# Four value tiles at once in the first block, and the key panels after them from whole weight units

## The chip, the cores and the metric

The kernel runs on the 8 cores of one Trainium2 chip, one program for all, with no exchange between the cores. A core has TensorE (matmuls and the transposes that go through them), VectorE, ScalarE, GpSimd and SyncE, each with its own instruction stream that it works off in order, and they wait for one another on semaphores. TensorE writes into PSUM, which here is an array `ps` of 8 banks of 512 float32 per partition. The time is the device time in microseconds of the slowest core.

## The reference, cut to what matters

One decoder layer in float32: a mixer (pooling and an mLSTM with a matrix memory), cross-attention into 256 memory tokens, and a SwiGLU FFN, each between two RMS norms. The change lies in the first part of the mixer:

```python
h = rmsnorm(x, g_mix_pre[l])                 # x is 2048 x 1024
proj = h @ w_in[l]
qk = jax.nn.silu(causal_depthwise_conv(proj[..., OFF_Q:OFF_V], conv_qk[l]))
k = qk[..., MLSTM_WIDTH:].reshape(B, S, H, dh)                 # 4 heads of 128
v = proj[..., OFF_V:OFF_O].reshape(B, S, H, dh)                # 4 heads of 128
gates = proj[..., OFF_GATE:] + b_gate[l]                       # 4 input, 4 forget gates
hm = mlstm_heads(q, k, v, gates[..., :H], gates[..., H:])      # state over all tokens
```

Each core makes 256 tokens of the output; for the state of its mLSTM it needs keys, values and gates of all tokens before its own.

## The kernel before, in words

**Blocks.** A core runs over four blocks of 512 tokens. Per block TensorE makes 4 value tiles (`values(b, i)`: 128 tokens by 512 value columns and 8 gate columns, in two neighbouring banks) and 4 key panels (`keys(b, h)`: 128 key channels of head h by 512 tokens, in one bank). Every product runs over 8 slices of the model dimension (`k`) and in three matmuls, since each operand is kept as a rounded high part and a low part: a value tile is 8 x 3 x 2 = 48 matmuls of 256 or 264 columns, a key panel 8 x 3 = 24 of 512. The blocks are followed by the core's own queries, the attention and the FFN, untouched here.

**The stream of units.** Inputs and weights arrive in units of 128 x 1024 in an order written out by hand (`STREAM`). SyncE copies unit n into `raw[n % 4]` as soon as the unit four places before it has been split. ScalarE writes the high part (L913, L915), VectorE the low part (L1248, L1252); `advance(to)` brings either engine up to unit `to`. A unit of x is also squared on ScalarE (`square`, L926), and the squares are added on VectorE (L1265, L1272). In the first block the units are, four times over, `w_v`, `x`, `w_k`; there `w_k` j holds k-slices 2j and 2j+1 of all four heads, cut out of the four panels by a strided copy. Then come x4 to x7, units 12 to 15, which are block 1's tokens.

**The first block** (`first_panels`, L443). TensorE takes one group of units after the other: for each, two value tiles (0 and 1) and three key panels (0 to 2) grow by two k-slices. All eight banks are used: 2 and 3, 4 and 5 for the value tiles, 0, 1 and 6 for the panels, 7 for the sums of squares. Value tiles 2 and 3 and panel 3 follow from the units that are there by then.

**What hangs on it.** `sum_squares` turns the added squares into one number per token (L513); ScalarE (`guess`) and VectorE (`newton`) make the norm scale `rs` of it; `keep_values` (ScalarE, L962, L968) scales a value tile out of PSUM and its gates into `gates`; `spread_rs` (TensorE, L525) and `spread_out` (ScalarE, L949) lay `rs` out along the tokens in `rs_rows`. `key_panel(b, h)` on VectorE copies a panel out of PSUM times `rs_rows` (L1387, which raises `k_out`), and convolves it (L1374, L1376); `silu_panel` follows on ScalarE (L976). `log_gates` (VectorE, L1320 to L1327) and, in its middle, `soft_gates` (ScalarE, L1012, L1013) make the log gates; `weigh`, `decay_weights`, `turn_gates` and `turn_columns` make the decay weights of them. `keys(b, h)` waits until the panel two before it has left its bank (`k_out`). The order of all this is the order in which each engine's code calls it; no scheduler moves anything.

Of the kernel before, what the change touches and what calls it, by code (L numbers as in the profile page):

```python
# [13 lines left out]
ACT = mybir.ActivationFunctionType  # L14
# [5 lines left out]
P = 128  # L20
SEQ = 2048
D = 1024
# [26 lines left out]
RAW = 4  # L49
# [21 lines left out]
        + [(name, j) for name in ("wq", "wv", "wo") for j in range(KT)] + ffn_order())  # L71
STREAM = []
for kk in range(4):
    STREAM += [("w_v", kk), ("x", kk), ("w_k", kk)]
STREAM += [("x", j) for j in range(4, 16)] + [("mem", 0), ("mem", 1)]
POST_AT = len(STREAM)
STREAM += POST
# [55 lines left out]
def program(nc, t):  # L133
    with ExitStack() as es:
# [151 lines left out]
        H_BANK = (M0, 4), (2, 4)  # L286
        MK_BANK = M0, M1, 2, 3
        WQ_BANK = M0, M1, 2, 3
        v_bank = lambda n: VB + 2 * (n % 2)
        k_bank = lambda n: M0 if n == 2 else KB + n % 2  # L290
        ss_bank = lambda n: (M1, KB, M0, M0, M0)[n]

        def parts(n):

            name, j = STREAM[n]
            data = raw[:, n % RAW, 0:width(n)]
            if name == "w_k":
                at = slice(2 * j * P, 2 * (j + 1) * P)
                return data.rearrange("p (h n) -> p h n", h=HEADS), [w_slots[:, :, low, at] for low in range(2)]
            return data, [slot(slot_of(n), low)[:, 0:width(n)] for low in range(2)]  # L300
        RX_BANK = 0, M0
        half_of = lambda a: slice(a * BANK, (a + 1) * BANK)
# [9 lines left out]
        @block.sync  # L312
        def _(sp):

            for n in range(2):
                name, j = STREAM[n]
                sp.dma_start(raw[:, n, 0:width(n) // 2], t[name][j][:, 0:width(n) // 2]).then_inc(ld_first[n], 16)
            for n in range(2):
                name, j = STREAM[n]
                sp.dma_start(raw[:, n, width(n) // 2:width(n)], t[name][j][:, width(n) // 2:]).then_inc(ld[n], 16)  # L320
            for n in range(2, len(STREAM)):
                name, j = STREAM[n]
                if n >= RAW:

                    sp.wait_ge(*split_done(n - RAW))
                    if STREAM[n - RAW] in SQUARED:
                        sp.wait_ge(squared, SQUARED.index(STREAM[n - RAW]) + 1)
                at = slice(2 * j * P, 2 * (j + 1) * P)
                source = t[name][:, :, at].rearrange("h p n -> p h n") if name == "w_k" else t[name][j]
                sp.dma_start(parts(n)[0], source).then_inc(ld[n % RAW], 16)  # L330
            for n in range(2 * TT):
                sp.wait_ge(out_ready, n + 1)
                at = half_of(n % 2)
                sp.dma_start(t["out"][n // 2, :, at], normed_out[n // 2][:, at]).then_inc(stored, 16)
            sp.wait_ge(stored, 32 * TT)
# [73 lines left out]
        def _(pe):  # L409
# [30 lines left out]
            def panel_w(s, k):  # L440
                return [slot(s, low)[:, k * P:(k + 1) * P] for low in range(2)]

            def first_panels():  # L443

                for kk in range(4):
                    for k in (2 * kk, 2 * kk + 1):
                        pe.wait_ge(first_lo, 2) if k == 0 else ready(AT["x", kk])
                        for i in range(2):
                            ins = value_step(0, i, k)
                            if k == KT - 1:  # L450
                                ins.then_inc(v_done, 1)
                    ready(AT["w_k", kk])
                    if kk == 3:
                        sum_squares(0)
                    for k in (2 * kk, 2 * kk + 1):
                        for h in range(3):
                            ins = three(ps[:, k_bank(h)], panel_w(K_SLOT + h, k),
                                        [xcols(0, k, low, 0, BLK) for low in range(2)], k == 0, k == KT - 1)
                            if k == KT - 1:
                                ins.then_inc(k_done, 1)  # L460

            def keys(b, h):

                n = HEADS * b + h
                pe.wait_ge(k_out, n - 1)
                if b and h < 2:

                    pe.wait_ge(kn_ready, BT * b - 1 + h)
                for k in range(KT):
                    if b and h == HEADS - 1 and k == KT // 2:  # L470
                        sum_squares(b + 1)
                    ins = three(ps[:, k_bank(n)], panel_w(K_SLOT + h, k),
                                [xcols(b, k, low, 0, BLK) for low in range(2)], k == 0, k == KT - 1)
                ins.then_inc(k_done, 1)
# [31 lines left out]
            def sum_squares(n):  # L506

                pe.wait_ge(summed, n + 1)
                if n > 1:

                    pe.wait_ge(arg_ready, n)
                for i in range(BT if n < BLOCKS else 2):
                    ins = nc.tensor.matmul(ps[:, ss_bank(n), i:i + 1], square_space[:, 0, i * P:(i + 1) * P], ones[:],  # L513
                                           start=True, stop=True)
                ins.then_inc(ss_done, 1)

            def spread_rs(n):

                pe.wait_ge(rs_ready, n + 1)
                if n:  # L520

                    pe.wait_ge(arg_ready, n)
                for i in range(BT if n < BLOCKS else 2):
                    col = rs[:, BT * n + i:BT * n + i + 1] if n < BLOCKS else m_rs[:, i:i + 1]
                    ins = nc.tensor.matmul(ps[:, M1, i * P:(i + 1) * P], col.to_broadcast([P, P]), ident[:],  # L525
                                           start=True, stop=True)
                ins.then_inc(rs_spread, 1)

            def turn_gates(b):

                pe.wait_ge(gates_ready, b + 1)

                pe.wait_ge(rs_out, b + 1)
                if b:
                    pe.wait_ge(state_ready, b)
                else:
                    pe.wait_ge(k_out, 3)
                for i in range(BT):
                    nc.tensor.transpose(ps[0:HEADS, M0, i * P:(i + 1) * P], gate_sets[:, b % 2, i, 0:HEADS], ident[:])
                    ins = nc.tensor.transpose(ps[0:HEADS, M1, i * P:(i + 1) * P], soft[:, i], ident[:])  # L540
                ins.then_inc(rows_turned, 1)
# [19 lines left out]


            pe.wait_ge(consts, 7)
            first_panels()
            spread_rs(0)
            values(0, 2)
            values(0, 3)
            keys(0, 3)
            for b in range(1, BLOCKS):
                values(b, 0)  # L570
                if b > 1:
                    spread_rs(b)
                    turn_columns(b - 1)
                values(b, 1)
                if b == 1:
                    turn_gates(0)
                values(b, 2)
                if b == 1:
                    spread_rs(1)
# [320 lines left out]
        def _(act):  # L900
# [37 lines left out]

            def guess(n):
                act.wait_ge(ss_done, n + 1)  # L940
                m = BT if n < BLOCKS else 2
                rsqrt_start(nc, own, rs_y0[:, 0:m], ps[:, ss_bank(n), 0:m], 1.0 / D, EPS).then_inc(rs_guess, 1)

            def spread_out(n):
                act.wait_ge(rs_spread, n + 1)
# [43 lines left out]
            act.wait_ge(ld_small, 16)  # L989
            first_units()  # L990
            square(1)
            advance(12)
            guess(0)
            keep_values(0, 0)
            spread_out(0)
            keep_values(0, 1)
            advance(13)
            act.preload_act_table(ACT.Silu)
            silu_panel(0)
            advance(14)  # L1000
            keep_values(0, 2)
            advance(15)
            silu_panel(1)
            advance(16)
            keep_values(0, 3)
            act.preload_act_table_set(LOG_EXP)
            advance(17)
            guess(1)

            def soft_gates(b):  # L1010
                act.wait_ge(mag_ready, b + 1)
# [7 lines left out]
                nc.scalar.activation(arg[:, 0:size], arg[:, 0:size], ACT.Exp, bias=neg_m[:]).then_inc(weights_ready, 1)  # L1019

            soft_gates(0)
            keep_values(1, 0)
            act.preload_act_table(ACT.Silu)
            silu_panel(2)
            silu_panel(3)
            act.preload_act_table_set(LOG_EXP)
            keep_values(1, 1)
            advance(18)
            decay_weights(0)
            keep_values(1, 2)  # L1030
            spread_out(1)
            advance(19)
# [204 lines left out]
        def _(dve):  # L1237
# [49 lines left out]
            def newton(n):  # L1287
                dve.wait_ge(rs_guess, n + 1)
                m = BT if n < BLOCKS else 2
                to = rs[:, BT * n:BT * n + m] if n < BLOCKS else m_rs[:]  # L1290
                rsqrt_end(nc, own, to, rs_y0[:, 0:m], ps[:, ss_bank(n), 0:m], rs_tmp[:, 0:m], 1.0 / D, EPS).then_inc(rs_ready, 1)

            def weigh_keys(b, i):
                n = BT * b + i
# [96 lines left out]
                convolve(n, HEADS + h, BLK)  # L1391

            first_units()
            advance(12)
            newton(0)
            dve.wait_ge(consts, 7)
            key_panel(0, 0)
            advance(13)
            key_panel(0, 1)
            advance(16)  # L1400
            key_panel(0, 2)
            newton(1)
            log_gates(0)
            key_panel(0, 3)
            advance(17)
            weigh(0)
            for b in range(1, BLOCKS):
                if b > 1:
                    advance(block_target(b, 0))
# [394 lines left out]
```

## Time and profile before

| | us |
|---|---|
| median of 3 runs (lowest, highest) | 606.78 (604.51, 607.44) |
| the profiled execution | 606.65 |
| its span, slowest core (fastest core) | 604.8 (600.3) |
| TensorE busy in that span | 586.3 (97%) |
| VectorE busy | 422.6 (70%) |
| ScalarE busy | 297.4 (49%) |

The profiled execution took 606.65 us on the device, 1.8 us more than the span from the first to the last instruction of its slowest core, and lies 0.13 us under the median. The chain of waits that ends last is TensorE for 90% of the span. TensorE's granted clock is full in nearly the whole span (a mean of 0.997 to 0.999 of full speed on each core).

### The profile page before, as it was taken

Reading aid. Unit: us, or ns where it says so; the run is one execution under the profiler, and the core shown is the slowest. Engines: PE = TensorE matmul, PEld = TensorE weight load, DVE = VectorE, ACT = ScalarE, POOL = GpSimd, SP = SyncE. Lnnn points to the kernel's source line nnn. Section 1 sums busy time; section 2 is a strip of 40 time slices with the busy share of each in tenths; the row PEclk is TensorE's granted clock in tenths of the full one; section 3 lists DMA queues with packets and bytes.
Section 4 is the critical chain, followed back from the end, with each engine's and each line's share of the span. In section 5 each row is a group of like instructions: output and inputs, shape, how many; then the busy total and the mean of one; then the engine's idle time right before and its main releaser. Section 6 shows DMA issues by size and latency. Waiting matters only on the chain.

```text
span 604.8 us, 9882 instructions; the slowest of 8 cores (600.3 to 604.8 us)
## 1 busy us (share of the span) xinstructions
PE 586.3 (97%) x3924; PEld 536.6 (89%) x3924; DVE 422.6 (70%) x711; ACT 297.4 (49%) x502; POOL 8.1 (1%) x24
## 2 busy tenths in 40 slices
PE   3999999999999999999999999999999999999995
PEld 3899998899899888979889988878999999999994
DVE  2839967926763599988799786778666556665665
ACT  4729552355253344447465564557444444434343
POOL 1000000000000001000000000000000000000000
PEclk9999999999999999999999999999999999999999
DMA  7732120012012103529646634623666565556411
GB/s 206 229 126 89 55 103 36 2 56 83 1 36 70 36 35 122 173 77 280 235 164 215 215 127 155 190 90 135 212 212 198 184 190 194 175 186 197 175 70 69
DMA packets 24588, 81.71 MB, mean 135 GB/s; under 512 B 2720, under 2 KB 4768, under 8 KB 24544
## 3 DMA queue, kind: packets, MB, share of 16 engines
q1 hardware_dynamic: 23136, 76.59, 38.6%
q0 software_dynamic: 1264, 4.46, 2.3%
q8 instruction: 31, 0.51, 0.3%
q14 instruction: 13, 0.11, 0.1%
q10 hardware_dynamic: 144, 0.05, 0.0%
HBM read 80.04 MB, written 1.05 MB: 134 GB/s over the span
## 4 chain that ended last, share of the span: by engine, by line
PE 90%; DVE 6%; DMA 2%; ACT 1%; issue 1%; SPq 0%; DVEq 0%; ACTq 0%
PE ps L416 23%; PE ps L418 22%; PE ps L417 22%; PE ps L427 8%; PE ps L428 7%; PE ps L502 2%; DMA raw<-in_w_k 2%; DVE conv L1376 1%; PE ps L488 1%; PE ps L525 1%; DVE v_slots L1252 1%; DVE w_slots L1252 1%; PE ps L848 1%; PE ps L513 1%; PE ps L729 1%
## 5 line engine op out<-in xcount | busy, mean ns | idle before, releaser
L1252 DVE TENSOR_TENSOR w_slots<-raw,w_slots 128x1024 fp32r<-128x1024 f32 x58 | 69.5, 1221 | 25.7 <-ACT w_slots L915 25.5
L1252 DVE TENSOR_TENSOR v_slots<-raw,v_slots 128x1024 fp32r<-128x1024 f32 (+1 forms) x59 | 70.7, 1223 | 23.6 <-ACT v_slots L915 23.4
L915 ACT ACTIVATE w_slots<-raw 128x1024 fp32r<-128x1024 f32 x58 | 59.2, 1047 | 6.0 <-DMA raw<-in_wq 3.0
L416 PE MATMUL ps<-turned,w_slots 128*128 128x256 f32 x216 | 61.2, 283 | 0.9 <-DVE turned L1631 0.9
L915 ACT ACTIVATE v_slots<-raw 128x1024 fp32r<-128x1024 f32 (+1 forms) x59 | 60.2, 1051 | 2.6 <-DMA raw<-in_w_v 1.4
L418 PE MATMUL ps<-turned,w_slots 128*128 128x256 f32 x216 | 61.1, 283 | 0.0
L417 PE MATMUL ps<-turned,w_slots 128*128 128x256 f32 x216 | 61.1, 283 | 0.0
L417 PE MATMUL ps<-turned,v_slots 128*128 128x256 f32 x200 | 56.0, 280 | 0.0
L418 PE MATMUL ps<-turned,v_slots 128*128 128x256 f32 x200 | 56.0, 280 | 0.0
L416 PE MATMUL ps<-turned,v_slots 128*128 128x256 f32 x200 | 55.9, 280 | 0.0
L427 PE MATMUL ps<-v_slots,late_slots 128*128 128x264 f32 x192 | 47.0, 287 | 0.0
L428 PE MATMUL ps<-v_slots,late_slots 128*128 128x256 f32 x192 | 46.5, 281 | 0.0
L416 PEld LDWEIGHTS ps<-turned,w_slots 128*128 128x128 f32 x216 | 41.4, 192 | 1.6 <-issue 1.1
L417 PEld LDWEIGHTS ps<-turned,w_slots 128*128 128x128 f32 x216 | 41.4, 192 | 0.4
L418 PEld LDWEIGHTS ps<-turned,w_slots 128*128 128x128 f32 x216 | 41.4, 192 | 0.0
L417 PEld LDWEIGHTS ps<-turned,v_slots 128*128 128x128 f32 x200 | 37.6, 188 | 0.4
L416 PEld LDWEIGHTS ps<-turned,v_slots 128*128 128x128 f32 x200 | 37.6, 188 | 0.4
L418 PEld LDWEIGHTS ps<-turned,v_slots 128*128 128x128 f32 x200 | 37.9, 190 | 0.0
L1376 DVE SCALAR_TENSOR_TENSOR conv<-u,columns,conv 128x512 f32<-128x512 f32 x48 | 36.1, 752 | 1.7
L427 PEld LDWEIGHTS ps<-v_slots,late_slots 128*128 128x128 f32 x192 | 36.2, 188 | 0.3 <-issue 0.3
L428 PEld LDWEIGHTS ps<-v_slots,late_slots 128*128 128x128 f32 x192 | 36.2, 188 | 0.0
L416 PE MATMUL ps<-late_slots,w_slots 128*128 128x512 f32 (+1 forms) x96 | 35.4, 369 | 0.0
(326 smaller groups left out, 1535.4 us busy)
## 6 DMA issues: line engine op xcount, KB each, us to landing
raw<-in_w_gate SPq DMA_DIRECT2D x22, 512.0 KB, 3.2
raw<-in_w_up SPq DMA_DIRECT2D x22, 512.0 KB, 4.5
raw<-in_w_down SPq DMA_DIRECT2D x22, 512.0 KB, 4.0
raw<-in_x SPq DMA_DIRECT2D x15, 512.0 KB, 3.9
raw<-in_wk SPq DMA_DIRECT2D x8, 512.0 KB, 3.6
raw<-in_w_out SPq DMA_DIRECT2D x8, 512.0 KB, 5.5
raw<-in_wq SPq DMA_DIRECT2D x8, 512.0 KB, 4.2
raw<-in_wv SPq DMA_DIRECT2D x8, 512.0 KB, 4.2
```

Source lines behind the costliest of these rows:

```text
L416: nc.tensor.matmul(out, w[0], x[0], start=start, stop=False)
L417: nc.tensor.matmul(out, w[0], x[1], start=False, stop=False)
L418: return nc.tensor.matmul(out, w[1], x[0], start=False, stop=stop)
L427: nc.tensor.matmul(ps[:, bank, 0:VA], x[xl], w[wl][:, 0:VA], start=begin, stop=end)
L428: ins = nc.tensor.matmul(ps[:, bank + 1, 0:VW - VA], x[xl], w[wl][:, VA:VW], start=begin, stop=end)
L488: ins = nc.tensor.transpose(ps[:, bank, h * P:(h + 1) * P], k_t[:, h, i * P:(i + 1) * P], ident[:])
L502: ins = nc.tensor.matmul(out, kn[:, i % 2, h], vn[:, v_slot(n), h], start=i == 0 and h % 2 == 0, stop=i == tiles - 1 and h % 2 == 1)
L513: ins = nc.tensor.matmul(ps[:, ss_bank(n), i:i + 1], square_space[:, 0, i * P:(i + 1) * P], ones[:], start=True, stop=True)
L525: ins = nc.tensor.matmul(ps[:, M1, i * P:(i + 1) * P], col.to_broadcast([P, P]), ident[:], start=True, stop=True)
L915: ins = nc.scalar.activation(hi, data, ACT.Copy)
L1252: ins = nc.vector.tensor_tensor(lo, data, hi.bitcast(F32), ALU.subtract)
L1376: ins = nc.vector.scalar_tensor_tensor(to, tap(c), taps[:, panel, c:c + 1], to, ALU.mult, ALU.add)
```

## The change

The units of the first block come as four pairs `w_v`, `x`, and then four whole units of `w_k`, each now one head's panel over all eight k-slices, copied without a stride. TensorE lets all four value tiles of block 0 grow together (`first_values`), in eight banks: 0 and 1, 6 and 7, 2 and 3, 4 and 5. Then come `keys(0, 0)` to `keys(0, 3)` in banks 0 and 1 in turn; panels 0 and 1 wait for value tile 0 to have left these banks, panels 2 and 3 for the panel two before. The sums of squares of block 0 go into the last four columns of bank 1, beside value tile 0. `spread_rs(0)` stands in the middle of the first key panel, `turn_gates(0)` one value tile earlier.

On ScalarE and VectorE the calls around them are set in a new order: the gates' chain (`soft_gates(0)`, `log_gates(0)`) stands before the first key panel, and x4 and x5 (units 12 and 13) are split between, x6 after panel 0 and x7 after panel 1.

```diff
-    STREAM += [("w_v", kk), ("x", kk), ("w_k", kk)]
+    STREAM += [("w_v", kk), ("x", kk)]
+STREAM += [("w_k", j) for j in range(4)]
...
-        v_bank = lambda n: VB + 2 * (n % 2)
-        k_bank = lambda n: M0 if n == 2 else KB + n % 2
-        ss_bank = lambda n: (M1, KB, M0, M0, M0)[n]
+        v_bank = lambda n: (KB, M0, VB, VB + 2)[n] if n < BT else VB + 2 * (n % 2)
+        k_bank = lambda n: KB + n % 2
+        ss_bank = lambda n: (KB + 1, KB, M0, M0, M0)[n]
+        ss_at = lambda n: BANK - BT if n == 0 else 0
...
+            def first_values():
+
+                for k in range(KT - 2):
+                    pe.wait_ge(first_lo, 2) if k == 0 else ready(AT["x", k // 2])
+                    for i in range(BT):
+                        value_step(0, i, k)
+                ready(AT["x", 3])
+                for i in range(BT):
+                    value_step(0, i, KT - 2)
+                    if i == 0:
                         sum_squares(0)
+                    value_step(0, i, KT - 1).then_inc(v_done, 1)
...
             def keys(b, h):
 
                 n = HEADS * b + h
-                pe.wait_ge(k_out, n - 1)
+                if n < 2:
+
+                    pe.wait_ge(v_out, 1)
+                else:
+                    pe.wait_ge(k_out, n - 1)
+                if b == 0:
+                    ready(AT["w_k", h])
...
                 for k in range(KT):
                     if b and h == HEADS - 1 and k == KT // 2:
                         sum_squares(b + 1)
+                    if n == 0 and k == KT // 2:
+                        spread_rs(0)
...
@@ ScalarE @@
             square(1)
-            advance(12)
+            advance(10)
             guess(0)
             keep_values(0, 0)
+            advance(11)
+            keep_values(0, 1)
+            advance(12)
+            keep_values(0, 2)
+            keep_values(0, 3)
             spread_out(0)
-            keep_values(0, 1)
-            advance(13)
-            act.preload_act_table(ACT.Silu)
-            silu_panel(0)
             advance(14)
-            keep_values(0, 2)
-            advance(15)
-            silu_panel(1)
-            advance(16)
-            keep_values(0, 3)
-            act.preload_act_table_set(LOG_EXP)
-            advance(17)
-            guess(1)
...
             soft_gates(0)
+            act.preload_act_table(ACT.Silu)
+            silu_panel(0)
+            advance(15)
+            silu_panel(1)
+            advance(16)
+            act.preload_act_table_set(LOG_EXP)
+            advance(17)
+            guess(1)
             keep_values(1, 0)
...
@@ VectorE @@
             first_units()
+            advance(10)
+            newton(0)
             advance(12)
-            newton(0)
             dve.wait_ge(consts, 7)
+            log_gates(0)
+            advance(14)
             key_panel(0, 0)
-            advance(13)
+            advance(15)
             key_panel(0, 1)
             advance(16)
             key_panel(0, 2)
+            key_panel(0, 3)
             newton(1)
-            log_gates(0)
-            key_panel(0, 3)
+            weigh(0)
             advance(17)
-            weigh(0)
```

How it stands on the engines. ScalarE, from the spreading of block 0's scales on, before (late_slots are the units of x4 to x7, mag is soft_gates, k_t is silu_panel):

```order
L949 ACTIVATE rs_rows<-ps 128x512 [waits rs_spread]
L962 ACTIVATE vn<-ps,rs 128x2x128 [waits rs_ready,v_done]
L962 ACTIVATE vn<-ps,rs 128x2x128
L968 ACTIVATE gates<-ps,rs 128x8
L913 ACTIVATE late_slots<-raw,columns 128x512 [waits ld0]
L913 ACTIVATE late_slots<-raw,columns 128x512
L926 ACTIVATE square_space<-raw 128x1024 [waits ss_done]
L998 ACT_TABLE_LOAD
L976 ACTIVATE k_t<-conv 128x512 [waits conv_done]
```

And now:

```order
L955 ACTIVATE rs_rows<-ps 128x512 [waits rs_spread]
L915 ACTIVATE late_slots<-raw,columns 128x512 [waits ld0]
L915 ACTIVATE late_slots<-raw,columns 128x512
L928 ACTIVATE square_space<-raw 128x1024 [waits ss_done]
L915 ACTIVATE late_slots<-raw,columns 128x512 [waits ld1]
L915 ACTIVATE late_slots<-raw,columns 128x512
L928 ACTIVATE square_space<-raw 128x1024
L1011 ACTIVATE mag<-mag 128x16 [waits mag_ready]
L1012 ACTIVATE mag<-mag 128x16 [waits act_own]
L1021 ACT_TABLE_LOAD
L982 ACTIVATE k_t<-conv 128x512 [waits conv_done]
```

Two units of x and then the soft gates now stand between the spreading and the first Silu; the soft gates stood after x8 before. VectorE, up to the first key panel's copy out of PSUM (u), before:

```order
L122 TENSOR_TENSOR rs<-rs_tmp,rs_y 128x4 [waits dve_own]
L1386 COPY u<-tails 128x3 [waits rs_out,k_done,consts]
L1387 TENSOR_TENSOR u<-ps,rs_rows 128x512 [waits dve_own]
```

And now:

```order
L1334 SCALAR_TENSOR_TENSOR soft<-gates,mag 128x16 [waits softplus,dve_own]
L1335 TENSOR_TENSOR soft<-soft,columns 128x16 [waits dve_own]
L1255 SCALAR_TENSOR_TENSOR late_slots<-raw,columns,late_slots 128x512 [waits hi_ready] x4
L1272 TENSOR_TENSOR square_space<-square_space 128x1024 [waits squared]
L1394 COPY u<-tails 128x3 [waits rs_out,k_done,dve_own]
L1395 TENSOR_TENSOR u<-ps,rs_rows 128x512 [waits dve_own]
```

The copy of panel 0 moved behind the second half of log_gates, which waits for ScalarE's soft gates, and behind the low parts of x4 and x5.

## Rows read from the trace of the kernel before

**Rows 1.** The cores: span, mean granted TensorE clock.
```profile
core 2: 604.8 us, clock 0.998
...
core 5: 602.5 us, clock 0.999
core 6: 602.3 us, clock 0.999
```

**Rows 2.** TensorE's waits in the whole span: total, times, longest.
```profile
PE ps L427 <- DVE x_slots L1284: 7.9, 2, 6.9
PE ps L416 <- DVE w_slots L1252: 1.9, 1, 1.9
```

**Rows 3.** Busy time by stretch: window, length, then each engine's busy us.
```profile
100.00:200.00 100.00, 100.00 (x692) 92.39 (x692) 59.50 (x125) 40.49 (x74) 0.66 (x1) 1.00 0.11 38
```

**Rows 4.** Timeline of TensorE on core 6: start, length, what, idle before.
```profile
9.18 0.56 PE L427 MATMUL ps<-v_slots,x_slots 128*128 128x264 f32 x1 [9.18 <-DVE x_slots L1284]
...
14.30 0.31 PE L428 MATMUL ps<-v_slots,x_slots 128*128 128x256 f32 x1
14.45 0.39 PE L416 MATMUL ps<-x_slots,w_slots 128*128 128x512 f32 x1
```

**Rows 5.** Timeline of TensorE on core 2, the slowest.
```profile
15.66 0.79 PE L416 MATMUL ps<-x_slots,w_slots 128*128 128x512 f32 x1 [1.89 <-DVE w_slots L1252]
...
18.81 0.55 PE L417 MATMUL ps<-x_slots,w_slots 128*128 128x512 f32 x1
...
21.51 0.28 PE L427 MATMUL ps<-v_slots,x_slots 128*128 128x264 f32 x1
...
24.40 0.39 PE L416 MATMUL ps<-x_slots,w_slots 128*128 128x512 f32 x1
...
28.52 0.28 PE L427 MATMUL ps<-v_slots,spare_slots 128*128 128x264 f32 x1
```

**Rows 6.** Chain that ended last: sum_squares(0) and spread_rs(0).
```profile
38.53 0.79 PE ps L513 x8
...
43.54 0.89 PE ps L525 x8
```

**Rows 7.** Timeline of ScalarE, core 2.
```profile
15.84 1.34 ACT L913 ACTIVATE x_slots<-raw,columns 128x512 fp32r<-128x512 f32 x2 [0.21 <-DMA raw<-in_x]
...
18.03 1.04 ACT L915 ACTIVATE w_slots<-raw 128x1024 fp32r<-128x1024 f32 x1
...
44.47 0.60 ACT L949 ACTIVATE rs_rows<-ps 128x512 f32<-128x512 f32 x1 [2.62 <-PE ps L525]
...
49.43 0.63 ACT L976 ACTIVATE k_t<-conv 128x512 f32<-128x512 f32 x1
49.97 1.32 ACT L913 ACTIVATE late_slots<-raw,columns 128x512 fp32r<-128x512 f32 x2
...
68.24 0.21 ACT L1012 ACTIVATE mag<-mag 128x16 f32<-128x16 f32 x1 [1.65 <-DVE mag L1322]
```

**Rows 8.** Timeline of VectorE, core 2.
```profile
17.21 1.41 DVE L1248 SCALAR_TENSOR_TENSOR x_slots<-raw,columns,x_slots 128x512 fp32r<-128x512 f32 x2 [0.30 <-ACT x_slots L913]
...
24.09 1.41 DVE L1248 SCALAR_TENSOR_TENSOR spare_slots<-raw,columns,spare_slots 128x512 fp32r<-128x512 f32 x2 [1.91 <-ACT spare_slots L913]
...
26.67 1.23 DVE L1252 TENSOR_TENSOR w_slots<-raw,w_slots 128x1024 fp32r<-128x1024 f32 x1
...
45.20 0.17 DVE L1386 COPY u<-tails 128x3 f32<-128x3 f32 x1 [4.45 <-ACT rs_rows L949]
45.40 0.69 DVE L1387 TENSOR_TENSOR u<-ps,rs_rows 128x512 f32<-128x512 f32 x1
...
49.22 1.41 DVE L1248 SCALAR_TENSOR_TENSOR late_slots<-raw,columns,late_slots 128x512 fp32r<-128x512 f32 x2
...
68.81 0.18 DVE L1326 SCALAR_TENSOR_TENSOR soft<-gates,mag 128x16 f32<-128x16 f32 x1 [0.30 <-ACT mag L1013]
...
69.11 0.16 DVE L1386 COPY u<-tails 128x3 f32<-128x3 f32 x1
```

More of the change, by code:

```diff
@@ L296, in parts @@
             data = raw[:, n % RAW, 0:width(n)]
-            if name == "w_k":
-                at = slice(2 * j * P, 2 * (j + 1) * P)
-                return data.rearrange("p (h n) -> p h n", h=HEADS), [w_slots[:, :, low, at] for low in range(2)]
             return data, [slot(slot_of(n), low)[:, 0:width(n)] for low in range(2)]
@@ L327, in _ @@
                         sp.wait_ge(squared, SQUARED.index(STREAM[n - RAW]) + 1)
-                at = slice(2 * j * P, 2 * (j + 1) * P)
-                source = t[name][:, :, at].rearrange("h p n -> p h n") if name == "w_k" else t[name][j]
-                sp.dma_start(parts(n)[0], source).then_inc(ld[n % RAW], 16)
+                sp.dma_start(parts(n)[0], t[name][j]).then_inc(ld[n % RAW], 16)
             for n in range(2 * TT):
@@ L441, in panel_w @@
                 return [slot(s, low)[:, k * P:(k + 1) * P] for low in range(2)]
[L443 to L453, printed above, removed]
-                        sum_squares(0)
[L455 to L460, printed above, removed]
+            def first_values():
[7 more added lines that the diff above has]
+                    if i == 0:
+                        sum_squares(0)
+                    value_step(0, i, KT - 1).then_inc(v_done, 1)
             def keys(b, h):
                 n = HEADS * b + h
-                pe.wait_ge(k_out, n - 1)
+                if n < 2:
[4 more added lines that the diff above has]
+                    ready(AT["w_k", h])
                 if b and h < 2:
@@ L508, in sum_squares @@
                 pe.wait_ge(summed, n + 1)
+                if n == 1:
+                    pe.wait_ge(k_out, 3)
                 if n > 1:
@@ L512, in sum_squares @@
                 for i in range(BT if n < BLOCKS else 2):
-                    ins = nc.tensor.matmul(ps[:, ss_bank(n), i:i + 1], square_space[:, 0, i * P:(i + 1) * P], ones[:],
-                                           start=True, stop=True)
+                    at = ss_at(n) + i
+                    ins = nc.tensor.matmul(ps[:, ss_bank(n), at:at + 1], square_space[:, 0, i * P:(i + 1) * P], ones[:],
+                                           start=n > 0, stop=n > 0)
                 ins.then_inc(ss_done, 1)
@@ L522, in spread_rs @@
                     pe.wait_ge(arg_ready, n)
+                else:
+                    pe.wait_ge(v_out, 2)
                 for i in range(BT if n < BLOCKS else 2):
@@ L535, in turn_gates @@
                     pe.wait_ge(state_ready, b)
-                else:
-                    pe.wait_ge(k_out, 3)
                 for i in range(BT):
@@ L563, in _ @@
             pe.wait_ge(consts, 7)
[L564 to L568, printed above, removed]
+            first_values()
+            for h in range(HEADS):
+                keys(0, h)
             for b in range(1, BLOCKS):
@@ L573, in _ @@
                     turn_columns(b - 1)
-                values(b, 1)
                 if b == 1:
                     turn_gates(0)
+                values(b, 1)
                 values(b, 2)
@@ L940, in guess @@
                 act.wait_ge(ss_done, n + 1)
+                if n == 0:
+                    act.wait_ge(v_done, 1)
                 m = BT if n < BLOCKS else 2
-                rsqrt_start(nc, own, rs_y0[:, 0:m], ps[:, ss_bank(n), 0:m], 1.0 / D, EPS).then_inc(rs_guess, 1)
+                ss = ps[:, ss_bank(n), ss_at(n):ss_at(n) + m]
+                rsqrt_start(nc, own, rs_y0[:, 0:m], ss, 1.0 / D, EPS).then_inc(rs_guess, 1)
             def spread_out(n):
@@ L1027, in _ @@
             keep_values(1, 1)
+            decay_weights(0)
             advance(18)
-            decay_weights(0)
             keep_values(1, 2)
@@ L1290, in newton @@
                 to = rs[:, BT * n:BT * n + m] if n < BLOCKS else m_rs[:]
-                rsqrt_end(nc, own, to, rs_y0[:, 0:m], ps[:, ss_bank(n), 0:m], rs_tmp[:, 0:m], 1.0 / D, EPS).then_inc(rs_ready, 1)
+                ss = ps[:, ss_bank(n), ss_at(n):ss_at(n) + m]
+                rsqrt_end(nc, own, to, rs_y0[:, 0:m], ss, rs_tmp[:, 0:m], 1.0 / D, EPS).then_inc(rs_ready, 1)
             def weigh_keys(b, i):
```

## The prediction

> **What bounds the kernel now.** I read the list of cores first. The span is set by core 2, 604.8 us, while cores 5 and 6 needed 602.5 and 602.3 [rows 1]; so a few microseconds happen on some cores only. The reader is to see next, in TensorE's waits, that core 2 waited twice for x at the very start (6.9 and 1.0 us) and once 1.9 us for the first `w_k` unit, and nowhere else for as much as 1 us [rows 2]. The table by stretch shows TensorE busy for 100.00 of the 100 us after that, VectorE for 59.5 [rows 3]. So whatever TensorE loses in the first block is lost to the end, and what it saves there is saved.
>
> The timelines of TensorE then show two kinds of loss at the start. Core 6 begins at 9.18 and goes on without a gap; its first 24 value matmuls end where the first key matmul starts, 14.45 [rows 4]. At full clock 24 value matmuls took 24.40 - 21.51 = 2.89 us, 0.120 each, and 18 key matmuls 28.52 - 24.40 = 4.12 us, 0.229 each [rows 5]. Core 6 thus lost 5.27 - 2.89 = 2.4 us at half clock, and nothing else. Core 2 had the two gaps, and still worked at half clock in the keys that began at 15.66, up to the one at 18.81 [rows 5]. Its loss is 2.9 us of gaps and the half-clock work around them.
>
> **The change, part by part.** The matmuls are the same in number and shape: 192 of values, 96 of keys, one `sum_squares` of 0.79 and one `spread_rs` of 0.89 us [rows 6] in block 0. Banks and code order cost nothing in themselves.
>
> *The supply at the start.* Two units (`w_v`, `x`) now feed 48 value matmuls, 5.8 us at full clock, where three units fed 24 value and 18 key matmuls, 2.9 + 4.1 = 7.0 us. ScalarE needs 2.19 us for a unit of x with its square (15.84 to 18.03) and about 1.04 for a weight unit [rows 7], VectorE 2.58 (24.09 to 26.67) and 1.23 [rows 8]: 3.8 us for a pair at most. The pair is hidden. Only x1 can be late, since 48 matmuls from 6.94 at the earliest cover less than the copy takes: in the trace x1's low part is done 2.8 us after ScalarE begins it (15.84, then VectorE 17.21 and 1.41 more) [rows 7, 8]. In the new order x1 travels one place earlier, so I let ScalarE begin it between 13.3 and 14.6, and it is ready at 16.1 to 17.4 on core 2, where TensorE could take it at about 15.1 (24 matmuls in 5.3 us at half clock as on core 6, 24 more in 2.9). Core 2 keeps a gap of 0.9 to 2.2 us instead of 2.9, and gains some 1.5 us of half-clock work: 2 to 4 us in all. On the cores without gaps nothing is gained, and these, at 602.5 us, are then the slowest.
>
> *The key panels.* Let V be the time when the values of block 0 end and `keys(0, 0)` begins. `keep_values(0, 0)` costs no wait: tile 0 is done 36 matmuls, 4.3 us, before V, and the guess, `newton` and the copy take some 2.5 us. TensorE alone would end `keys(0, 0)` with the spreading in it at V + 24 x 0.229 + 0.89 = V + 6.4, `keys(0, 1)` at V + 11.9, and all four at V + 22.9.
>
> Now the other engines, in the order of their code. The spreading begins after 12 key matmuls, V + 2.75, and ends at V + 3.64. ScalarE's copy takes 0.6 [rows 7]: V + 4.2. Then come x4 and x5, 2 x 2.19: V + 8.6. The soft gates, until VectorE goes on behind them, take 68.81 - 68.24 = 0.57 [rows 7, 8]: V + 9.2. VectorE has long been standing in the middle of `log_gates(0)`; it needs 0.30 more (68.81 to 69.11) and then splits x4 (1.33) and x5 with the addition (2.58) [rows 8]: V + 13.4. Only then does it copy panel 0 out, 0.2 + 0.69 (45.20 to 46.09) [rows 8]: `k_out` rises at V + 14.3. `keys(0, 2)`, which takes over panel 0's bank, wanted it at V + 11.9. This is a new wait of 2.4 us. Queued behind it are all later matmuls.
>
> The second turn: from the start of one key panel on VectorE it takes 4.02 to the end of the convolution (45.20 to 49.22), 0.54 for Silu (49.43 to 49.97), 1.37 until x6's high part is there for VectorE (15.84 to 17.21), and 2.58 for the low part and the addition [rows 7, 8]: 8.5 us for one round, while TensorE needs 5.5 for a panel. So `keys(0, 3)` waits 3.0 us for panel 1. The third: after panel 1 the same path to x7's low part is 4.02 + 0.54 + 1.37 + 1.41 = 7.3 us, V + 13.4 + 8.5 + 7.3 = V + 29.2. `values(1, 0)` needs x7; TensorE would be there at V + 11.9 + 2.4 + 5.5 + 3.0 + 5.5 = V + 28.3, and waits 0.9. The three together are 6.3 us, which is V + 29.2 against V + 22.9.
>
> *What comes after.* The copy of panel 2 raises the `k_out` that the new wait in `sum_squares(1)` asks for at about V + 32.1, as TensorE gets there (29.2 + 24 x 0.120); I take 0 to 0.3 us. `newton(1)` ends some 4.0 + 4.0 + 1.0 us after the start of panel 2's copy at V + 31.2, V + 40.2, and `keep_values(1, 0)` at V + 41.2, while `values(1, 2)` wants the bank at about V + 42.4: hidden by 1.2 us. From there on every call stands as before, with TensorE full [rows 3], so the 6.3 us reach the end.
>
> *Moves at no cost.* `turn_gates(0)` one tile earlier: its inputs are there since V + 9.5. `decay_weights` ahead of x9: hidden behind `values(1, 2)`. The whole `w_k` copies: the last is needed at V + 17, and its place in the stream is three units behind x3.
>
> **The sum.** On a core without gaps, 602.5 + 6.3 = 608.8 us of span. Core 2: 604.8 - (2 to 4) + 6.3 = 607.1 to 609.1. The profiled execution lay 1.8 us above its span: 610.6 us. It stands 0.13 us under the median, which I leave out. Against 606.78 that is +3.8 us, 0.6% slower.
>
> **The rivals.**
>
> *The key panels' path is hidden* (the opposite of the three waits). Then only the early gaps go, and the slowest core is one like core 5: 602.5 + 1.8 = 604.3, 0.4% faster, and not slower. The place is the first wait, `k_out` of panel 0; the point from which it decides is V + 11.9: the path of 14.3 us would have to be 2.4 us shorter, and each later round 3.0. For it speaks that VectorE has over 40% free time later [rows 3]; against it that every link stands in one order of code and has a duration from a row. 10%.
>
> *All cores begin earlier.* Core 2 began 2.2 us before core 6 [rows 2, 4]. If the whole copies that now follow the first halves let these land sooner everywhere, V falls by up to 2.2 us, half of it being 609.5 and all of it 608.4. Against it: the first four copies are the same and are issued first. 8%.
>
> *The clock falls in the new waits.* None of the rows has a gap of 2 us or more at full clock, so the price is bounded below by nothing and above by the work at half clock after a gap: from 15.66 to beyond 18.81, about 3.5 us, of which half, 1.7, is lost [rows 5], for each of the two larger waits. That gives 610.6 to 614.0, with one fall 612.3. The half clock of core 6's first matmuls came after an engine that had not worked at all. 8%. The Trainium skill says in "TensorE: Matmul & The Clock Gate", section "What's actually happening", that the throttled state is the default and that activity releases it; by that rule an idle engine goes back to half clock, and this rival would be the case.
>
> **How the numbers follow.** The forecast has 74%, with a range of its own of 609.3 to 611.9: the slowest core's early loss moves by about 1 us from run to run, as the runs of before do (604.51 to 607.44), and the path of 29.2 us may be off by 0.5. I say 610.6 us, and 608.3 to 613.0 as the range, which leaves out the hidden path and the two-fold fall of the clock. A measurement of this kernel can tell about 0.5% from no change, that is 603.7 and 609.8 us. Faster: 6%, the lower half of the hidden path. Same: 27%, the rest of it, most of the earlier start, and the lower fifth of the forecast. Slower: 67%.
>
> **What would show it.** In the waits of TensorE the line of the key matmuls has VectorE's copy of the key panel as releaser, twice, 2.4 and 3.0 us, and about 50 us into the span; then 0.9 us for the low part of x7 at the first value tile of block 1. VectorE has a gap of some 5.5 us before the second half of `log_gates(0)`, released by ScalarE. On core 2 the gap of 1.9 us before the keys is gone. From `values(1, 1)` on TensorE shows no new wait. All cores are longer than 606 us, and nearer to one another than before. I am wrong if `k_out` of panel 0 comes before `keys(0, 1)` has ended, or if a core starts its first matmul much under 7 us; also if value tiles wait for x2 or x3.

## The result, and the profile after

The changed kernel takes 611.38 us (median of 4 runs, 610.16 to 611.95), where before takes 605.85 (4 runs); the ratio is 1.0088, with a 95% interval of 1.0055 to 1.0120. It was forecast at 610.6 us, slower: 3.8 us above before, where 5.5 were measured. Measured again on another chip it took 611.25 us against 605.21, ratio 1.0101 (1.0087 to 1.0115). In a few executions, whatever the kernel, the cores of a die show a lower clock and the time is 639 to 679 us; medians and ratios leave these out.

| | before | after |
|---|---|---|
| profiled execution, us | 606.65 | 610.16 |
| its span, slowest core (fastest) | 604.8 (600.3) | 608.3 (606.3) |
| TensorE busy | 586.3 | 585.9 |
| VectorE busy | 422.6 | 422.7 |
| ScalarE busy | 297.4 | 297.3 |

No engine has more to do. The cores (name, span, mean granted clock), to be set beside [rows 1]:

```profile
core 0: 608.3 us, clock 0.996
core 1: 606.3 us, clock 0.996
core 2: 607.9 us, clock 0.993
...
core 5: 606.7 us, clock 0.996
core 6: 608.3 us, clock 0.995
```

They are closer together than before (2.0 us apart, not 4.5), all at a higher level, and each has a slightly lower mean clock. TensorE's waits on core 6 (what waited for what: total, times, longest), to be set beside [rows 2]:

```profile
PE ps L424 <- DVE x_slots L1291: 8.5, 1, 8.5
PE ps L413 <- DVE u L1395: 3.6, 2, 2.4
PE ps L413 <- DVE turned L1641: 0.9, 1, 0.9
PE ps L424 <- DVE late_slots L1255: 0.9, 1, 0.9
```

L413 is a key matmul and L1395 VectorE's copy of a key panel out of its bank: twice TensorE waits for that, 2.4 and 1.2 us, and once 0.9 us for the low part of x7 (L1255, `late_slots`). The wait for `turned` was there before, also with 0.9 us. Nothing waits for x1, x2 or x3 any more. Six more cores have the same three waits. Core 0 alone differs: its second is 2.8 us, and it has none for x7:

```profile
PE ps L413 <- DVE u L1395: 5.2, 2, 2.8
```

TensorE's timeline around the waits, core 6 again (start, length, what, idle before):

```profile
36.99 1.05 PE L531 MATMUL ps<-ident,rs 128*128 128x128 f32 x8
...
48.64 0.50 PE L413 MATMUL ps<-x_slots,w_slots 128*128 128x512 f32 x1 [2.40 <-DVE u L1395]
...
49.99 0.63 PE L415 MATMUL ps<-x_slots,w_slots 128*128 128x512 f32 x1
50.41 0.63 PE L413 MATMUL ps<-x_slots,w_slots 128*128 128x512 f32 x1
...
57.20 0.50 PE L413 MATMUL ps<-x_slots,w_slots 128*128 128x512 f32 x1 [1.17 <-DVE u L1395]
...
63.79 0.36 PE L424 MATMUL ps<-v_slots,late_slots 128*128 128x264 f32 x1 [0.86 <-DVE late_slots L1255]
63.99 0.28 PE L425 MATMUL ps<-v_slots,late_slots 128*128 128x256 f32 x1
...
66.75 0.95 PE L517 MATMUL ps<-ones,square_space 128*128 128x1 f32 x8
```

The two rows at 49.99 and 50.41 are 0.42 us apart, where key matmuls at full clock follow one another every 0.23 us: the clock had fallen behind the first wait. The table by stretch says so too (window, length, busy us of TensorE, its weight load, VectorE, ScalarE, GpSimd, then the granted clock):

```profile
46.00:49.60 3.60, 1.20 (x6) 0.82 (x5) 3.43 (x7) 0.00 (x0) 0.00 (x0) 1.00 0.81 228
49.60:53.20 3.60, 3.60 (x11) 2.77 (x10) 2.01 (x3) 1.49 (x3) 0.00 (x0) 0.53 0.16 64
53.20:56.00 2.80, 2.80 (x12) 1.98 (x11) 2.33 (x3) 1.32 (x2) 0.00 (x0) 0.99 0.01 3
```

TensorE was idle for 2.4 us of the first stretch at a granted clock of 1.00; after work had gone on for about 1.2 us the clock stood at 1.2 GHz for some 3.4 us (0.47 of 3.6 us lost, at half clock). VectorE had stood waiting for ScalarE until 43.48, and was catching up while TensorE was idle, from 46.24 to 48.64:

```profile
43.48 0.18 DVE L1334 SCALAR_TENSOR_TENSOR soft<-gates,mag 128x16 f32<-128x16 f32 x1 [5.48 <-ACT mag L1012]
43.69 0.17 DVE L1335 TENSOR_TENSOR soft<-soft,columns 128x16 f32<-128x16 f32 x1
43.79 2.73 DVE L1255 SCALAR_TENSOR_TENSOR late_slots<-raw,columns,late_slots 128x512 fp32r<-128x512 f32 x4
46.44 1.22 DVE L1272 TENSOR_TENSOR square_space<-square_space 128x1024 f32<-128x1024 f32 x1
47.69 0.17 DVE L1394 COPY u<-tails 128x3 f32<-128x3 f32 x1
...
53.67 1.41 DVE L1255 SCALAR_TENSOR_TENSOR late_slots<-raw,columns,late_slots 128x512 fp32r<-128x512 f32 x2 [1.99 <-ACT late_slots L915]
...
56.25 0.17 DVE L1394 COPY u<-tails 128x3 f32<-128x3 f32 x1
...
62.23 1.42 DVE L1255 SCALAR_TENSOR_TENSOR late_slots<-raw,columns,late_slots 128x512 fp32r<-128x512 f32 x2 [2.00 <-ACT late_slots L915]
```

5.5 us in the middle of `log_gates(0)` behind ScalarE's soft gates, then x4 and x5, and only at 47.69 panel 0; then 2.0 us more behind Silu and x6's high part, and again 2.0 before x7's low part (62.23).

### The profile page after: what moved, and what is told of

Read it like the earlier page. It is cut to its first block, busy times and chain, and to the rows that moved or that the text cites. A ratio compares the mean times of both kernels' runs of the same rounds, so it can differ in the third digit from the quotient of the medians.

```text
span 608.3 us, 9884 instructions; the slowest of 8 cores (606.3 to 608.3 us)
## 1 busy us (share of the span) xinstructions
PE 585.9 (96%) x3924; PEld 535.6 (88%) x3924; DVE 422.7 (69%) x711; ACT 297.3 (49%) x502; POOL 8.1 (1%) x24
## 4 chain that ended last, share of the span: by engine, by line
PE 84%; DVE 10%; ACT 3%; DMA 2%; issue 1%; DVEq 0%; SPq 0%; ACTq 0%
PE ps L413 20%; PE ps L415 20%; PE ps L414 20%; PE ps L424 8%; PE ps L425 8%; PE ps L501 2%; DVE conv L1384 2%; DMA raw<-in_wv 1%; DVE v_slots L1259 1%; DMA raw<-in_x 1%; PE ps L487 1%; DVE late_slots L1255 1%; ACT late_slots L915 1%; PE ps L531 1%; DVE u L1395 1%
## 5 line engine op out<-in xcount | busy, mean ns | idle before, releaser
L413 PE MATMUL ps<-turned,w_slots 128*128 128x256 f32 x216 | 61.2, 283 | 0.9 <-DVE turned L1641 0.9
L413 PE MATMUL ps<-turned,v_slots 128*128 128x256 f32 x200 | 55.9, 280 | 0.0
L413 PEld LDWEIGHTS ps<-turned,w_slots 128*128 128x128 f32 x216 | 41.4, 192 | 1.6 <-issue 1.1
L982 ACT ACTIVATE k_t<-conv 128x512 f32<-128x512 f32 x16 | 10.0, 631 | 58.9 <-DVE conv L1384 58.9
L413 PEld LDWEIGHTS ps<-turned,v_slots 128*128 128x128 f32 x200 | 37.5, 188 | 0.5
```

The costliest lines, as they stand in the source:

```text
L413: nc.tensor.matmul(out, w[0], x[0], start=start, stop=False)
L982: nc.scalar.activation(k_t[:, h], conv[:, n % 2], ACT.Silu).then_inc(silu_done, 1)
```

## The experiments

The loss is read from one stretch of the traces, from the spreading of block 0's scales (L531, 36.99 above) to block 1's sum of squares (L517, 66.75): **29.8 us** on seven cores of the changed kernel's first profile, 30.3 on the eighth.

**e1: the key panels first.** Only the order of calls is changed.

```diff
 # ScalarE
             spread_out(0)
-            advance(14)
...
             soft_gates(0)
+            advance(14)
             act.preload_act_table(ACT.Silu)
             silu_panel(0)
-            advance(15)
+            advance(16)
             silu_panel(1)
-            advance(16)
 # VectorE
             log_gates(0)
-            advance(14)
+            advance(13)
             key_panel(0, 0)
-            advance(15)
+            advance(14)
             key_panel(0, 1)
             advance(16)
```

> Changed kernel with another order of the calls alone: on ScalarE the soft gates directly behind the spreading of the scales, then x4 and x5, and x7 ahead of the second Silu; on VectorE key panel 0 goes behind x4 only, panel 1 behind x5, x6 and x7 behind panel 1. Theory (the order on VectorE and ScalarE makes the three waits): counted from V, the start of the key panels, panel 0 leaves its bank at V+8.3 (wanted V+11.9), panel 1 at V+14.9 (wanted V+17.4), x7 is split at V+21.9 (wanted V+22.9): all three waits go, and with them the half-clock matmuls behind the first. 611.4 - 6.3 = 605 us, 604 to 606, at or a little under the kernel before. Rival (the new banks, or the values-first order itself, cost the time): it stays at 610 to 612 us.

Measured: 604.27 us (10 runs, 602.67 to 604.90), ratio to before 0.9972 (0.9956 to 0.9988). Its TensorE waits on core 7, the slowest:

```profile
PE ps L424 <- DVE x_slots L1290: 7.4, 1, 7.4
PE ps L413 <- DVE turned L1640: 0.9, 1, 0.9
PE ps L413 <- DVE late_slots L1693: 0.9, 1, 0.9
...
PE ps L424 <- DVE x_slots L1254: 0.3, 1, 0.3
```

No wait for a key panel is left. The 0.9 us for `late_slots` lie at 346 us, far behind the first block; core 6 of the changed kernel has 0.5 us there. L531 and L517 on core 7, and the first value matmul of block 1:

```profile
37.29 1.05 PE L531 MATMUL ps<-ident,rs 128*128 128x128 f32 x8
...
57.26 0.28 PE L424 MATMUL ps<-v_slots,late_slots 128*128 128x264 f32 x1
...
60.14 0.95 PE L517 MATMUL ps<-ones,square_space 128*128 128x1 f32 x8
```

The stretch is 60.14 - 37.29 = 22.85 us, and the same to 0.01 on all eight cores. So the changed kernel loses 29.76 - 22.85 = 6.9 us there (7.4 on the one core), and the difference of the times is 7.1. The banks and the values-first order cost none of the 7 us: the rival falls.

**e6: the same kernel once more**, with the changed kernel beside it.

> The kernel of e1 once more, with more rounds, since its gain over the kernel before is about 0.3%. 604 to 605 us, ratio 0.996 to 0.999. If e1's gain was chance, the interval takes in 1.

603.64 us (12 runs), ratio 0.9976 (0.9966 to 0.9986), a little under the 604 to 605 expected. This version is faster than the kernel before, by 0.24% (0.14 to 0.34), and than the changed one by 7.6 us.

**e5: the changed kernel again.**

> The changed kernel itself, on one chip with e6 to e8. In the traces its path from the spreading of the scales to block 1's sum of squares takes 29.8 us on seven cores and 30.3 on one, against 22.8 in e1: 7 us. If the whole of the time lies there, the changed kernel is 6.5 to 7.5 us slower than e6: 611 us against 604.3. If a part of the difference (611.4 against 604.3, taken in two jobs) was the chip's, it is under 6.

611.25 us, 7.6 us slower than e6 on the same chip, so the difference was not the chip's. In this profile two cores, the slowest among them, have waits of 2.4 and 2.8 us and a stretch of 30.3 us; the others have 2.4, 1.2 and 0.9 and 29.7 to 29.8.

**e7: VectorE's half of e1 alone**, on the changed kernel.

```diff
             log_gates(0)
-            advance(14)
+            advance(13)
             key_panel(0, 0)
-            advance(15)
+            advance(14)
             key_panel(0, 1)
```

> The changed kernel with only VectorE's calls moved as in e1 (panel 0 behind x4, panel 1 behind x5), ScalarE's order left as it is. Theory, counted from V: the soft gates still end at V+9.5, panel 0 leaves at V+11.8 (wanted V+11.9): the first wait goes. Panel 1 waits for x5 and then leaves at V+18.4, wanted V+17.4: a gap of 1.0. x7, still behind the second Silu on ScalarE, is split at V+25.4, wanted V+23.9: a gap of 1.5. Loss 2.5 us, if gaps of 1.0 and 1.5 us don't bring the clock down as the one of 2.4 did; 4.4 if they do. 607 or 609 us against 604.3 for e6. Rival (the order on ScalarE alone matters): as the changed kernel, 611.

606.94 us, ratio 1.0020 (1.0003 to 1.0036); 3.3 us slower than e6. The waits on core 1:

```profile
PE ps L424 <- DVE late_slots L1255: 1.5, 1, 1.5
PE ps L413 <- DVE u L1395: 0.9, 1, 0.9
```

The expected gaps were 1.5 and 1.0; the clock stayed up behind them. The stretch is 25.8 us, a loss of 3.0. So VectorE's calls, moved first, are worth 4.3 of the 7.6 us, and ScalarE's, moved after them, the other 3.3.

**e2: ScalarE's soft gates alone moved ahead of x4 and x5.**

```diff
             spread_out(0)
-            advance(14)
...
             soft_gates(0)
+            advance(14)
             act.preload_act_table(ACT.Silu)
```

> Changed kernel, with the soft gates on ScalarE ahead of x4 and x5 instead of behind them; nothing else. VectorE goes on in log_gates some 4.3 us earlier, but then has to wait for x5's high part, so its path to panel 0 is only 2.5 us shorter (V+11.8 instead of V+14.3): the first wait (2.4 us) goes. Theory that one path over VectorE and ScalarE sets the time: panel 1 then leaves at V+20.3, wanted V+17.4, a wait of 2.9 us. If a gap of that length makes TensorE fall to half clock for some 3.2 us as the gap of 2.4 us in the changed kernel does, keys(0, 3) ends at V+27.7 and the whole loss is 4.8 us, 1.3 us less than in the changed kernel: 610 us. If the clock stays, x7 decides at V+26.7, loss 3.8: 609 us. Rival (each wait is a cost of its own, the first one 2.4): 611.4 - 2.4 = 609.0, with the second wait still 1.2 us.

608.76 us, where 610 had been expected with a fall of the clock and 609 without. By the time alone the rival (609.0) fits as well as the theory. The trace decides: on no core is the wait of 1.2 us left, it has become one of 2.8.

```profile
PE ps L413 <- DVE u L1395: 2.8, 1, 2.8
PE ps L424 <- DVE late_slots L1255: 0.9, 1, 0.9
```

These are core 1's. Taking away the first wait of 2.4 us made the second longer by 1.6, so they are not costs of their own but one path. The path is 2.5 us shorter, and the time is 2.6 us shorter with it. Core 1, like two others, kept its clock and lost 4.3 us in the stretch (3.8 expected); four fell to half clock and lost 4.6 to 4.8 (4.8 expected); core 7 lost 6.0. I had set these losses against 6.1 us for the changed kernel, which is really 6.9; hence 608.8 and not 610.

**e3: x6 and x7 ahead of the two Silus on ScalarE.**

```diff
             soft_gates(0)
+            advance(16)
             act.preload_act_table(ACT.Silu)
             silu_panel(0)
-            advance(15)
             silu_panel(1)
-            advance(16)
```

> Changed kernel, with the high parts of x6 and x7 on ScalarE ahead of the two Silus instead of behind each; nothing else. VectorE no longer waits for Silu and x6 between two key panels: a round takes 4.0 + 2.6 = 6.6 us instead of 8.5. First wait unchanged, 2.4 us. Panel 1 leaves at V+20.9. If the clock falls behind the first wait as before (1.9 us lost), TensorE wants it only at V+21.7: no second and no third wait, and the loss is 2.4 + 1.9 = 4.3 us against 6.1: 609.6 us. If a lower clock costs nothing here, the second wait is 1.1 us and the loss 3.5: 608.8 us. Rival (VectorE's round is not what the second and third wait are made of): as the changed kernel, 611.4 us.

608.37 us (8 runs), 3.0 less than the changed kernel. Core 4, the slowest:

```profile
PE ps L413 <- DVE u L1394: 2.4, 1, 2.4
```

One wait is left on seven cores, with the clock low behind it, and the loss in the stretch is 4.2 to 4.4 us, as worked out. Here too the 6.1 us of the changed kernel are really 6.9; hence 608.4 and not 609.6. Core 0 alone kept its clock; there a second wait of 0.85 us appears and the loss is 3.9. The low clock and the wait largely stand in for one another.

**e4: a gap where VectorE has time to spare**, on e1's kernel.

```diff
-                    pe.wait_ge(k_out, n - 1)
+                    pe.wait_ge(k_out, 2 if n == 2 else n - 1)
```

> The kernel of e1 with one wait added on TensorE: keys(0, 2) starts only when panel 1, not panel 0, has left its bank. VectorE and ScalarE have time to spare there, so what the gap costs is seen by itself. The panel leaves at V+14.9, wanted V+11.9: a gap of 3.0 us. If a gap at full clock is followed by some 3.2 us at half clock and nothing hides them, the kernel is 3.0 + 1.9 = 4.9 us slower than e1. If the fall of the clock costs nothing by itself: 3.0 us slower.

608.46 us, 4.2 more than e1. The gap is 2.9 us on every core:

```profile
PE ps L413 <- DVE u L1394: 2.9, 1, 2.9
```

But the stretch is longer than e1's by 3.2 us on two cores, by 4.6 to 4.9 on five and by 6.0 on core 4. The table by stretch, core 1 and then core 4:

```profile
50.00:53.00 3.00, 3.00 (x14) 2.44 (x14) 2.86 (x5) 1.38 (x2) 0.00 (x0) 1.00 0.14 55
53.00:56.00 3.00, 3.00 (x15) 2.48 (x14) 2.96 (x5) 1.46 (x2) 0.00 (x0) 1.00 0.23 57
```

```profile
48.00:49.00 1.00, 0.00 (x1) 0.01 (x1) 0.90 (x4) 1.00 (x3) 0.00 (x0) 0.51 0.91 336
...
50.00:53.00 3.00, 3.00 (x8) 2.32 (x7) 2.89 (x5) 1.35 (x3) 0.00 (x0) 0.50 0.00 0
53.00:56.00 3.00, 3.00 (x11) 2.39 (x10) 2.96 (x5) 1.00 (x1) 0.00 (x0) 0.69 0.48 162
```

After the same gap core 1 keeps 1.00 and starts 27 matmuls in these six microseconds, core 4 has 0.50 and 0.69 and starts 17 (the table also counts a matmul that reaches in from before). On core 4 the clock was already down from 48.0 on, while TensorE was still idle (0.00 busy, granted 0.51). Two cores lost about the 3.0 us expected without a fall, five about the 4.9 expected with one. The fall of the clock does cost where nothing hides it, and as the slowest core sets the time and most cores fall, the kernel lost 4.2 us, between the 3.0 and the 4.9 expected.

**e8: the old order of the units**, on e6's kernel.

```diff
-    STREAM += [("w_v", kk), ("x", kk)]
-STREAM += [("w_k", j) for j in range(4)]
+    STREAM += [("w_v", kk), ("x", kk), ("w_k", kk)]
...
 # ScalarE
-            advance(10)
+            advance(12)
             guess(0)
...
 # VectorE
-            advance(10)
+            advance(12)
             newton(0)
```

> The kernel of e6 with the units in the old order, w_v, x, w_k four times (whole w_k units as in the changed kernel), and ScalarE and VectorE split all twelve ahead of the guess. It measures what taking w_k out of the groups is worth. In the kernel before, x1 was split at 15.3 to 18.6 us on the eight cores, where four growing value tiles want it some 7 to 8 us after the first matmul, at 14.5 to 17: gaps of 1 to 3 us on several cores, most of them at half clock. 605.5 to 607 us, 1.5 to 2.5 slower than e6. Rival (the order of the units doesn't matter, the four value tiles alone cover the supply): as e6.

609.37 us, 5.7 more than e6, more than twice what I expected. The gaps for x1 are as expected, 1.0 to 2.7 us on five cores. What I missed is at the other end of the values. On core 5, the slowest (607.8 us of span):

```profile
31.05 0.39 PE L423 MATMUL ps<-v_slots,spare_slots 128*128 128x264 f32 x1 [1.71 <-DVE spare_slots L1253]
32.92 1.86 PE L516 MATMUL ps<-ones,square_space 128*128 128x1 f32 x8 [0.88 <-DVE square_space L1277]
```

x3 itself comes 1.7 us late, its sum of squares 0.9 us late, and the eight small matmuls take 1.86 us where they took 0.95 in e1: the clock had fallen, and it was down for a good part of the stretch from 30 to 40 us (granted 0.71 and 0.61 in its two halves). All eight cores wait 0.3 to 0.9 us for the squares. Behind L531 the stretch is 22.85 us on all eight cores, as in e1: all of the loss comes before L531, the middle of the first key panel. Without `w_k` taken out of the groups, four growing value tiles are thus slower here than the kernel before. How much of the 5.7 us is the order of the copies, and how much the splitting of all twelve units that it brings with it, was not told apart.

## Why the prediction came out as it did

**The bound and the early part.** That a microsecond lost by TensorE in the first block reaches the end held: e1's stretch is 6.9 us shorter, and its time 7.1. That the cores without gaps would set the floor, at 604.3 us with the waits gone, held: e1 and e6 took 604.27 and 603.64. The waits for x1 are gone on all eight cores of the changed kernel's profile, also on core 1, which began at 6.8 us, where 0.9 to 2.2 us were to remain on an early core; in e1 three cores show one of 0.3 to 0.7 us, so the margin is thin.

The difference to before was forecast as 3.8 us and is 5.5, 1.7 more. Of these 0.8 lie in the changed kernel (611.38 against 610.6). The other 0.9 are chance: before was taken at 606.78 us, the median of three runs, and with a fourth it is 605.85.

**The first wait** was worked out as 2.4 us and is 2.40 on every core. The steps behind it too: counted from V (36.99 - 2.75 = 34.24 on core 6) VectorE goes on in the gates at V + 9.24 (9.2 forecast), begins panel 0 at V + 13.45 (13.4), panel 1 a round of 8.56 us later (8.5), and ends x7's low part at V + 29.4 (62.23 + 1.42; 29.2).

**The second wait was mis-sized: 3.0 us forecast, 1.2 measured** on most cores. The step that failed is the one that let TensorE run at full clock behind the first wait ("V + 11.9 + 2.4 + 5.5"). The clock fell there, a panel took 7.4 us and not 5.5, and the wait for panel 1 shrank by as much. On core 0, which kept full clock behind the first wait, the second is 2.8 us, near the 3.0 forecast. VectorE's path sets when panel 1 leaves, so by the rows the sum of the three waits does not depend on this step (no core of the changed kernel went without a fall, so this is worked out and not seen); e4 shows that the same fall costs 1.4 to 2.7 us where no such path covers it. The Trainium skill says in "TensorE: Matmul & The Clock Gate", section "What's actually happening", that the clock is set by how busy the array has been recently; the trace agrees in so far as the clock fell after the idle time, with a granted 1.00 in the stretch that holds the gap and 0.53 in the next, when TensorE was already busy again; two cores of e4 kept full clock behind a longer gap. The rival on the clock, given 8%, had the mechanism right and the price wrong: it put 1.7 us for each fall on top of 610.6, and here the fall is free on the cores where it comes behind the first wait. Where the fall came behind the second, nothing covered it fully: 7.4 us lost instead of 6.9. By the time alone, 611.38 us lies almost as near to that rival's 612.3 as to 610.6; it is the traces that tell the two apart.

**The sum of the waits was mis-sized as a term**: 6.3 us forecast (V + 29.2 less V + 22.9), 6.9 measured by the stretch. Both ends of it were a little off. The first value matmul of block 1 started at V + 29.55 (63.79), 0.35 later than forecast, of which 0.2 are x7's path and the rest lies between the end of its low part and the start of the matmul. Without waits, in e1, it starts at V + 22.7 (57.26, with V = 34.54 there), 0.2 earlier than forecast. The last 0.1 us is the restart behind the wait, where matmuls first follow one another more slowly (0.20 us from 63.79 to 63.99, and not 0.12). With 604.3 us and a loss of 6.9 us, or 7.4 where the clock fell behind the second wait (as on the slowest core of e5), one gets 611.2 to 611.7 us, which takes in the measured time. The 0.8 us that the forecast lacks fit into the 0.6 of this term and up to 0.5 for the clock.

**The rivals.** The hidden path fell; it is what e1 makes true by another order, and e1 then takes the 604.3 us that this rival priced. The earlier start: the first matmul came at 6.8 to 8.6 us against 6.9 to 9.2 before, but in the traces of e1 to e8 it lies anywhere from 6.3 to 9.2, so that this is run to run and shows nothing of the change. Of the signs named ahead, two failed: the second wait is 1.2 us and not 3.0 on most cores, and in a later run a core of the changed kernel had 605.2 us and another 610.1, so the cores are neither all above 606 nor always near one another.

## What to carry to other kernels

Follow each engine's code in its own order from the event that opens a stage to the one that the bound engine needs, add up the rows, and compare with the bound engine's own time for the stage; several waits along such a path are one cost: it falls by what the path gets shorter, and not by the waits that go, since taking one away can lengthen the next (e2: 1.2 us became 2.8). Copies that free a bank of the bound engine belong ahead of everything on that engine's helpers that has time: here moving a few calls was worth 7.6 us, and turned a loss of 1% into a gain of 0.24%. Growing more tiles per arriving unit paid here only with the order of the units changed as well (e8).

## What the runs showed of the hardware that was not expected

TensorE at full clock, idle for 2.4 us in a stretch otherwise full, went to 1.2 GHz on every core of the changed kernel, in both of its profiles: on 13 cores behind that gap, on three behind the next, of 2.8 us. The fall came 0.2 to 1.5 us after work had resumed (1.2 us on core 6).

In e2 to e4 some cores fell during the gap itself. On the two that fell earliest, 0.8 us (core 7 of e2) and 1.0 us (core 4 of e4) before work resumed, the clock stayed down for 6.8 us, and they lost most (6.0 us each in the stretch); on the others it stayed down for some 3.4 us.

Behind gaps of 0.9 and 1.5 us in e7 no core shows a fall. Behind the same gap of 2.9 us in e4 two cores kept the full clock, five lost 1.4 to 1.6 us to it and one 2.7. A gap of 0.9 us isn't always harmless: in e8, core 6 had one right before the eight one-column matmuls of the squares, and its clock fell 2.1 us later. What makes one core fall and another not under the same gap wasn't found.

The eight cores start their first matmul at 6.3 to 9.2 us, differently in every run, with the same program and first copies. What sets this wasn't tried.
